# Block one's feed-forward: the first four pairs of tiles are scaled and kept, and their taps, gates and products run beside later tiles

## The edit

In both layers' feed-forward of block one, the first four pairs are only scaled: `v_cfirst` writes each of the 8 scaled tiles to a slot of its own (gates in `GS`, values in `PB`), and ScalarE does nothing for them. Their taps, sigmoids, gates, products and splits are in `a_later` and `v_later`, two generators of 16 steps that are advanced beside the 36 later tiles, 0.15 of a step at each of a tile's four stops; they use four work slots in `RSb`. The tiles after them lose the branch for scaled tiles and, in pairs 4 and 5, the waits for the buffers of pairs 2 and 3.

```diff
--- before.py
+++ after.py
@@ -1726,34 +1726,80 @@
     CG, CS, CV_ = (1, 2), (3, 5), (4, 0)
 
 
+
     GS = pv(20000, [4, NT])
+    LATER = 4
+    FIRST = [GS, PB[:, :, :].rearrange("p a b -> p (a b)").rearrange("p (a b) -> p a b", b=NT)]
+    LG, LS, LV, LP = (RSb[:, i * NT:(i + 1) * NT] for i in range(4))
+
+    def a_later(E, name, conv):
+        e, (cw, cb) = E.e, conv
+        for j in range(LATER):
+            if j:
+                e.wait_ge(*at("l_gate", name, j - 1))
+            for what, dst, ch in (("g", LG, j), ("v", LV, HID // P + j)):
+                e.wait_ge(*at("scaled", name + what, j))
+                if what == "v" and j:
+                    e.wait_ge(*at("lo_done", name, j - 1))
+                act(E, dst, FIRST["gv".index(what)][:, j, :], ACT.Identity, scale=vc(cw, 3 * ch + 2), bias=vc(cb, ch)).then_inc(
+                    *sig("later_a", ("tap2", name + what, j)))
+                yield
+            e.wait_ge(*at("taps", name + "g", j))
+            act(E, LS, LG, ACT.Sigmoid).then_inc(*sig("later_a", ("gate_s", name, j)))
+            yield
+            e.wait_ge(*at("hid", name, j))
+            e.activation(HIDH[:, j, :], LV, ACT.Copy).then_inc(*sig("later_a", ("hh", name, j)))
+            yield
+
+    def v_later(E, name, conv):
+        e, (cw, cb) = E.e, conv
+        for j in range(LATER):
+            for what, dst, ch in (("g", LG, j), ("v", LV, HID // P + j)):
+                o = FIRST["gv".index(what)][:, j, :]
+                e.wait_ge(*at("tap2", name + what, j))
+                e.scalar_tensor_tensor(out=dst[:, 1:NT], in0=o[:, 0:NT - 1], scalar=vc(cw, 3 * ch + 1), in1=dst[:, 1:NT],
+                                       op0=MLT, op1=ADD).then_inc(*sig("later_v"))
+                e.wait_ge(*last("later_v"))
+                e.scalar_tensor_tensor(out=dst[:, 2:NT], in0=o[:, 0:NT - 2], scalar=vc(cw, 3 * ch), in1=dst[:, 2:NT],
+                                       op0=MLT, op1=ADD).then_inc(*sig("later_v", ("taps", name + what, j)))
+                yield
+            e.wait_ge(*at("gate_s", name, j))
+            e.tensor_tensor(LP, LG, LS, MLT).then_inc(*sig("later_v", ("l_gate", name, j)))
+            e.wait_ge(*last("later_v"))
+            e.tensor_tensor(LV, LV, LP, MLT).then_inc(*sig("later_v", ("hid", name, j)))
+            yield
+            e.wait_ge(*at("hh", name, j))
+            e.tensor_tensor(HIDL[:, j, :], LV, HIDH[:, j, :].bitcast(F32), SUB).then_inc(
+                *sig("later_v", ("xl", E.ep + 1, j), ("lo_done", name, j)))
+            yield
+
+    def a_cfirst(E, p, j, r, g):
+        pass
+
+    def v_cfirst(E, p, j, r, g):
+        v_scaled(E, p, j, r, g, FIRST["gv".index(p.name[-1])][:, j, :], ("scaled", p.name, j))
+
+    A_EVAC["cfirst"], V_EVAC["cfirst"] = a_cfirst, v_cfirst
 
     def a_taps(E, p, j, ch, dst, r, g, s):
         e, (cw, cb) = E.e, p.aux["conv"]
-        if p.aux["scaled"]:
-            e.wait_ge(*at("scaled", p.name, j))
-        else:
-            e.wait_ge(*at("mm", g))
-        act(E, dst, GS[:, s, :] if p.aux["scaled"] else banks[r % 3][:, 0:NT], ACT.Identity, scale=vc(cw, 3 * ch + 2), bias=vc(cb, ch)).then_inc(
+        e.wait_ge(*at("mm", g))
+        act(E, dst, banks[r % 3][:, 0:NT], ACT.Identity, scale=vc(cw, 3 * ch + 2), bias=vc(cb, ch)).then_inc(
             *sig("tap2", ("tap2", p.name, j)))
 
     def v_taps(E, p, j, ch, dst, r, g, s):
         e, (cw, cb) = E.e, p.aux["conv"]
-        o, freed = banks[r % 3], (("out", r),)
-        if p.aux["scaled"]:
-            v_scaled(E, p, j, r, g, GS[:, s, :], ("scaled", p.name, j))
-            e.wait_ge(*last("out_v"))
-            o, freed = GS[:, s, :], ()
+        o = banks[r % 3]
         e.wait_ge(*at("tap2", p.name, j))
         e.scalar_tensor_tensor(out=dst[:, 1:NT], in0=o[:, 0:NT - 1], scalar=vc(cw, 3 * ch + 1), in1=dst[:, 1:NT], op0=MLT,
                                op1=ADD).then_inc(*sig("taps"))
         e.wait_ge(*last("taps"))
         e.scalar_tensor_tensor(out=dst[:, 2:NT], in0=o[:, 0:NT - 2], scalar=vc(cw, 3 * ch), in1=dst[:, 2:NT], op0=MLT,
-                               op1=ADD).then_inc(*sig("taps", *freed, ("taps", p.name, j)))
+                               op1=ADD).then_inc(*sig("taps", ("out", r), ("taps", p.name, j)))
 
     def a_cgate(E, p, j, r, g):
         name, q = p.name[:-1], j % 2
-        if j >= 2:
+        if j >= LATER + 2:
             E.e.wait_ge(*at("gate", name, j - 2))
         a_taps(E, p, j, j, FT[:, CG[q], :], r, g, q)
         a_glu_rest(E, name)
@@ -1867,7 +1913,7 @@
 
     def glu(E, name, W, n, conv, halfway=None, t0=0):
         Wv = W.rearrange("(k p) c -> p k c", p=P)
-        E.rest, E.lo, E.conv = [], [], conv is not None
+        E.rest, E.lo, E.conv, later = [], [], conv is not None, None
         c = "c" if conv else ""
         for a in range(0, HID, 256):
             scaled = a < 512 or not conv
@@ -1875,8 +1921,13 @@
                 E.do(halfway)
             x, aux = ("u1" if conv else "u2", dict(made=f"u{E.nid}")) if scaled else ("x", {})
             aux["dense"], aux["t0"] = a >= 512, t0
-            E.run(E.part["project"](E, Proj(name + "g", Wv, 8, a, 256, a // P, n, x, c + "gate", conv=conv, scaled=scaled, **aux)))
-            E.run(E.part["project"](E, Proj(name + "v", Wv, 8, HID + a, 256, a // P, n, x, c + "val", conv=conv, scaled=scaled, **aux)))
+            gate, val = ("cfirst", "cfirst") if conv and scaled else (c + "gate", c + "val")
+            if conv and a == 512:
+                E.credit, later = 0.0, E.bg("later", name, conv)
+            E.run(E.part["project"](E, Proj(name + "g", Wv, 8, a, 256, a // P, n, x, gate, conv=conv, **aux)), later, 0.15)
+            E.run(E.part["project"](E, Proj(name + "v", Wv, 8, HID + a, 256, a // P, n, x, val, conv=conv, **aux)), later, 0.15)
+        if later is not None:
+            drain(later)
         E.do("glu_end", name)
         E.ep += 1
 
...
```

More of the change, by code:

```diff
@@ L3707, in program @@
          "hgrn_prep": v_hgrn_prep, "hgrn": v_hgrn, "diff": v_diff, "ret": v_ret, "gates": v_gates, "rgate": v_rgate, "split_do": v_split_do, "split_bh": v_split_bh, "split_rg": v_split_rg,
-         "glu_end": v_glu_end, "gains": v_second, "side": v_side, "mem_x": v_mem_x, "latent": v_latent, "heads": v_heads,
+         "glu_end": v_glu_end, "later": v_later, "gains": v_second, "side": v_side, "mem_x": v_mem_x, "latent": v_latent, "heads": v_heads,
          "prep": v_prep, "mla": mla_heads, "m_max": v_m_max, "m_prob": v_m_prob, "key_norm": v_key_norm, "rw_prep": v_rw_prep, "rw_gaps": v_rw_gaps, "rw_main": v_rw_main, "cross": cross_heads, "x_norm": v_x_norm,
@@ L3715, in program @@
           "scalars": a_scalars, "hgrn_prep": a_hgrn_prep, "hgrn": a_hgrn, "diff": a_diff, "ret": a_ret, "gates": a_gates,
-          "rgate": a_rgate, "split_do": a_split_do, "split_bh": a_split_bh, "split_rg": a_split_rg, "glu_end": a_glu_end, "side": a_side, "mem_x": a_mem_x, "latent": a_latent,
+          "rgate": a_rgate, "split_do": a_split_do, "split_bh": a_split_bh, "split_rg": a_split_rg, "glu_end": a_glu_end, "later": a_later, "side": a_side, "mem_x": a_mem_x, "latent": a_latent,
           "heads": a_heads, "prep": a_prep, "mla": mla_heads, "m_exp": a_m_exp, "m_turned": a_m_turned, "m_out": a_m_out, "key_norm": a_key_norm, "rw_prep": a_rw_prep, "rw_gaps": a_rw_gaps, "rw_main": a_rw_main, "cross": cross_heads, "x_square": a_x_square,
```

## The computation

```python
D_MODEL, D_FF, CONV_W, DEPTH = 1024, 2816, 3, 2

def rms_norm(x, g):
    xf = x.astype(F32)
    return xf * lax.rsqrt(jnp.mean(xf * xf, -1, keepdims=True) + EPS) * g

def ffn(h, g, w_ffn_in, conv_w, conv_b, w_ffn_out):       # h: (tokens, 1024)
    up = rms_norm(h, g) @ w_ffn_in                        # (tokens, 2 * 2816)
    up = jnp.pad(up, ((CONV_W - 1, 0), (0, 0)))           # causal, per channel
    c = conv_b + sum(conv_w[j] * up[j:j + l] for j in range(CONV_W))
    gate, val = jnp.split(c, 2, axis=-1)
    return (silu(gate) * val) @ w_ffn_out
```

## The kernel as it stood

| | before |
|---|---|
| median of 3 runs | 2786.02 us (2781.89 to 2791.76) |
| profiled execution, its own time | 2787.74 us |
| span of its trace, granted TensorE clock | 2785.9 us, 0.966 |
| TensorE matmul (PE) busy | 2595.2 us (93%) |
| GpSimd (POOL) busy | 1985.1 us (71%) |
| VectorE (DVE) busy | 1471.8 us (53%) |
| ScalarE (ACT) busy | 1349.5 us (48%) |
| chain that ended last | PE 71%, DVE 11%, POOL 8%, ACT 4%, issue 3%, DMA 2% |

### Its profile

How to read it: one execution, slowest core, us unless ns; L and a number is a source line. 1 busy time by engine, 2 the same in 40 slices (tenths; PEclk the granted TensorE clock), 3 DMA queues, 4 the chain that set the end, 5 groups by cost and what they waited for, 6 DMA issues and landing times.

```text
span 2785.9 us, 49291 instructions
## 1 busy us (share of the span) xinstructions
PE 2595.2 (93%) x19228; PEld 2405.0 (86%) x19228; DVE 1471.8 (53%) x2672; ACT 1349.5 (48%) x2339; POOL 1985.1 (71%) x2181
## 2 busy tenths in 40 slices
PE   6889999998999999999989999888989998899999
PEld 6889889898999888888989987678879997678999
DVE  5776432368727874333467564744454356554541
ACT  4434444555645444445455655541354455455543
POOL 6866557798989866558888985340269996456997
PEclk8999999999999999999999999889999998889999
DMA  6433334454665433335456653120136664223665
GB/s 200 129 87 97 107 106 128 120 151 139 183 173 151 129 91 107 107 107 146 125 147 198 198 160 107 46 76 1 31 114 188 184 175 114 61 83 111 178 187 154
DMA packets 682934, 354.90 MB, mean 127 GB/s; under 512 B 11121, under 2 KB 680913, under 8 KB 682321
## 3 DMA queue, kind: packets, MB, share of 16 engines
q1 hardware_dynamic: 680464, 343.45, 43.1%
q10 hardware_dynamic: 2240, 8.31, 0.8%
HBM read 350.67 MB, written 1.05 MB: 126 GB/s over the span
## 4 chain that ended last, share of the span: by engine, by line
PE 71%; DVE 11%; POOL 8%; ACT 4%; issue 3%; DMA 2%; ACTq 0%; DVEq 0%
PE pb L276 70%; POOL wl L345 8%; ACT pool L299 1%; DVE bx L655 1%; ACT wh L334 1%; DVE xl L784 1%; DVE pool L1078 1%; DMA raw<-in_w_in 1%; DVE bx L3265 1%; PE pb L553 0%; DMA raw<-in_w_ffn_in 0%; DMA raw<-in_ffn_w 0%; DVE pool L952 0%; ACT pool L300 0%; DVE pool L1077 0%
## 5 line engine op out<-in xcount | busy, mean ns | idle before, releaser
L345 POOL TENSOR_TENSOR wl<-raw,wh 128x256 fp32r<-128x256 f32 (+1 forms) x2164 | 1973.9, 947 | 790.9 <-ACT wh L334 790.4
L276 PE MATMUL pb<-xh,wh 128*128 128x272 f32 (+2 forms) x3104 | 947.4, 305 | 27.7 <-POOL wl L345 5.0
L334 ACT ACTIVATE wh<-raw 128x1024 fp32r<-128x1024 f32 (+2 forms) x669 | 690.4, 1034 | 458.5 <-PE pb L276 314.8
L276 PE MATMUL pb<-xl,wh 128*128 128x272 f32 (+2 forms) x3104 | 894.9, 288 | 0.0
L276 PE MATMUL pb<-xh,wl 128*128 128x272 f32 (+2 forms) x3104 | 894.0, 288 | 0.0
L276 PEld LDWEIGHTS pb<-xh,wh 128*128 128x128 f32 x3104 | 596.5, 192 | 55.7 <-issue 18.9
L276 PEld LDWEIGHTS pb<-xl,wh 128*128 128x128 f32 x3104 | 597.4, 192 | 3.3
L276 PEld LDWEIGHTS pb<-xh,wl 128*128 128x128 f32 x3104 | 596.1, 192 | 0.0
L276 PE MATMUL pb<-pool 128*128 128x128 f32 (+15 forms) x2064 | 334.2, 311 | 49.3 <-DVE pool L1078 14.6
L276 PEld LDWEIGHTS pb<-pool 128*128 128x128 f32 (+6 forms) x2064 | 243.4, 179 | 117.7 <-issue 24.2
L276 PE MATMUL pb<-u2h,wh 128*128 128x256 f32 x840 | 242.8, 289 | 4.9 <-DVE u2l L647 4.3
(11 more groups left out here) (374 smaller groups left out, 3841.0 us busy)
## 6 DMA issues: line engine op xcount, KB each, us to landing
raw<-in_w_in SPq DMA_DIRECT2D x208, 512.0 KB, 3.7
raw<-in_ffn_w SPq DMA_DIRECT2D x120, 512.0 KB, 4.0
raw<-in_w_ffn_in SPq DMA_DIRECT2D x88, 512.0 KB, 3.9
raw<-in_w_branch SPq DMA_DIRECT2D x48, 512.0 KB, 3.8
raw<-in_od_w_in SPq DMA_DIRECT2D x41, 512.0 KB, 3.8
raw<-in_w_ffn_out SPq DMA_DIRECT2D x32, 512.0 KB, 4.0
raw<-in_ev_w_in SPq DMA_DIRECT2D x20, 512.0 KB, 3.9
raw<-in_w_out SPq DMA_DIRECT2D x16, 512.0 KB, 3.9
```

The lines of the kernel that those rows point to most:

```text
L276: return e.matmul(out, lhsT=l, rhs=r, start=a, stop=z, skip_group_check=True)
L334: E.e.activation(hi, src, ACT.Copy).then_inc(*sig("weight_hi", ("hi", g)))
L345: E.e.tensor_tensor(lo[:, s, :], src[:, s, :], hi[:, s, :].bitcast(F32), SUB).then_inc(*sig("weight_lo", *[("lo", g, i) for i in ks]))
```

## A guess before measuring

The prediction took VectorE to bound the first tiles of each feed-forward. 26.6 us recoverable, less 3 for GpSimd and 10 given back beside later tiles, made about 14 us gained: 2772 us, range 2760 to 2783 us.

## Timing with the edit

Change in run time: -0.47%.

The changed kernel took 2772.57 us, the median of 6 runs (2766.70 to 2780.59), against 2786.25 us for the kernel before in 6 runs (2780.89 to 2791.76). The ratio is 0.9953, with a 95% interval of 0.9936 to 0.9971: 13.7 us less in the medians. The profiled execution of the changed kernel took 2766.70 us, with a span of 2764.9 us and a granted clock of 0.975.

The account below looks back on a forecast made before the run.

Parts of the forecast that it names:

- What the stage can give: First eight tiles of each feed-forward: VectorE sets the pace; at most about 26.6 us can come back in both layers.
- The 3 us for GpSimd: In both layers' freed stage, GpSimd's split of the weights is the next limit; 3 us left for it together.
- What the moved work gives back: Beside the later tiles, VectorE just filled, unevenness reaches banks: 4 us given back in first layer, 6 us in second.
- the price of the moved operations: Beside the later tiles: 16 taps at about 0.5 us, 12 two-operand operations at up to 0.99 us, some 19 us.
- The strongest way to the other side: Added steps, with ordered ScalarE waits, make VectorE bound all 27 tiles: 2786 to 2789 us; within 0.3% 0.21, slower 0.09.

## Review

### Why the prediction was right, and which term was mis-sized

The forecast was 2772 us, 14 us less; 13.7 us less was measured in 6 runs (ratio 0.9953, 0.9936 to 0.9971) and 0.9962 (0.9944 to 0.9979), some 11 us, in 12 more. Direction and range held. The terms of the sum did not all hold: put together as measured they give the 6.8 us by which the two feed-forwards shortened, and that the total came within 0.3 us of the forecast is luck.

**The main cause.** Before, VectorE's chain of scaling, taps, gates and products, beside its work for the norm, held up the PSUM banks in the first eight tiles of each of the two feed-forwards. With the chain moved away, the last of the eight tiles is scaled 27.1 us after the last residual addition before the stage instead of 45.2 us, and TensorE's waits for those banks, 7.5 us in the first layer and 6.3 us in the second, are gone. Most of that gain is given back beside the later tiles: the two feed-forwards together are only 6.8 us shorter.

**What the stage can give: about right.** The prediction read 26.6 us lost by TensorE in the two stages and left 3 us for GpSimd, so 23.6 us. Some 18 us of the 26.6 were idle time; the other 8.6 us were matmuls slower than 0.125 us each, at a granted clock of 0.92 and 0.88. With the same steps and their two work tiles put in PSUM, the feed-forwards fell from 163.2 us each to 149.9 and 150.5 us, 26.1 us together. The 3 us for GpSimd did not show: with the moved taps, gates and products left out, GpSimd and the DMA kept up and TensorE ran at 0.125 us a matmul without a gap from 657 to 740 us.

**What the moved work gives back: mis-sized, about half of what it is.** The prediction gave back 10 us. Against the 26.1 us that can be kept, the changed kernel kept 6.8, so it gave back 19.3: 10.9 us in the first layer and 8.4 us in the second. The step that failed is the price of the moved operations. Their 16 taps were put at 0.5 us each, read from taps of later tiles, which take one operand from PSUM; together with 12 two-operand operations this made some 19 us a layer. The moved taps read both operands from SBUF. Beside a GpSimd subtraction they mostly take 1.1 to 1.6 us, and once 6.43 us, so that the 28 operations took 35.0 us in the first layer and 32.9 us in the second. It is the taps that were mis-priced: they took 23.5 and 19.2 us instead of 8 us, while the 12 two-operand operations, put at up to 12 us, took 11.5 and 13.7 us. VectorE's idle time of some 20 us beside these tiles was not enough for that. Of the 10.9 us in the first layer 6.3 us are TensorE's waits for banks, 3.1 us of them for taps that stood behind the one of 6.43 us, and some 4.8 us are slower matmuls, at a granted clock of 0.60 and 0.57 in the stretches of 4 us behind the two longest waits; with the work tiles in PSUM there were no such waits and the clock stayed at 1.00. With the two work tiles in PSUM the same operations took no more than 0.51 us each, 26.5 us over both layers instead of 67.9 us, and the kernel 2755.3 us (ratio 0.9906, 0.9877 to 0.9935).

The Trainium skill, "SBUF — State Buffer", section "Who interferes with whom", says that a VectorE instruction with two SBUF inputs contends with a GpSimd instruction that reads SBUF, and one with at most one SBUF input outside the two-port modes does not. This case agrees: 0.49 to 0.51 us for the taps with one operand in PSUM, mostly 1.1 to 1.6 us with both in SBUF beside GpSimd, and 0.50 us with both in SBUF and GpSimd idle.

**The strongest way to the other side: its mechanism was there.** The prediction named VectorE as the bound of the later tiles as the way to no gain. It did become the bound for stretches: it was busy 29.2 of 30 us from 683 to 713 us, and its idle time in front of the taps fell from 19.8 us to 0.6 us. The chain ran on in the first layer: ScalarE waited 21.1 us for VectorE, GpSimd 15.6 us for ScalarE's halves of the weights, TensorE 6.3 us for banks (9.8 us in the second layer). Its cause was less the number of the operations and their waits in order than their length: with the same number and order and the work tiles in PSUM, TensorE waited for no such bank in the first layer and 3.9 us in the second. It cost less than the stage had gained, so the kernel is still faster.

**What stays open.** The two feed-forwards show 6.8 and 6.6 us in two profiled executions of the changed kernel, while the timings show 13.7 and some 11 us; the interval of the second set (6 to 16 us) holds 6.6 us, that of the first (8 to 18 us) doesn't quite. The remaining 4 to 7 us would lie in stages with the same code. Their sum came out at 2442.5 and 2458.5 us in those two executions and at 2456.8 us before, and it scatters over the same 16 us in the traces of the other variants. In the first pair of traces they differ by 14.2 us, and half of that, 7.1 us, lies ahead of the first feed-forward, where no moved work has run. Changing one layer alone gave ratios of 0.9985 (0.9966 to 1.0005) and 0.9973 (0.9957 to 0.9989), which doesn't settle it either. Whether the change shortens those stages at all, or the sample was lucky, is not shown.

### What to carry to other kernels

When work is moved from one stage to another, price it by the rows of the place that it goes to and of the memories that its operands then lie in: here the same tap was 0.5 us with one operand in PSUM and about 1.5 us with both in SBUF beside a busy GpSimd. Its old place is no price for the new one either: there it averaged 0.57 us from the same memory, mostly while GpSimd stood idle. If VectorE has to work beside GpSimd, keep one operand of its two-operand operations in a free PSUM bank; here this was worth another 19 us in the two feed-forwards. And moved work has a last moment as well: spread over all 36 tiles it ended too late, and TensorE waited 3.8 and 4.2 us for it.

### What the runs showed of the hardware that was not expected

One tap with both operands in SBUF took 6.43 us: GpSimd had subtracted without a gap since 548.35 us, and the tap ended only 0.30 us after the last of its subtractions, though GpSimd had begun four new ones in between. The first tap set aside was held so in four traces, for 6.43 and 6.46 us in two executions of the changed kernel, 6.65 us with the change in the first layer alone and 7.05 us, in the second layer, with the change there alone; each time it ended some 0.3 us after GpSimd's unbroken row. Nearly all others beside a busy GpSimd got through in 0.9 to 1.6 us, about the time of one such subtraction, and in that same row, before 642 us, VectorE's operations on two SBUF tiles for the norm took 0.6 to 1.0 us beside its shorter subtractions. So an unbroken row alone does not hold an operation until its end; what does is not shown.

GpSimd loses something too. In the row that held the tap its subtractions of 512 elements took 1.29 to 1.32 us; from 662 to 744 us, where VectorE got in between, their median was 1.49 us. Putting the work tiles in PSUM changed their average beside the later tiles little, from 1.431 to 1.415 us; the later tiles' own gates and products still read SBUF alone there.
